# A stick-breaking attention and short-convolution layer on 8 cores: output weights split in other steps, fill pieces moved ahead of two waits, the last centring in one instruction

## Chip, cores, metric

One Trainium2 chip, all 8 cores. The time is the device time of the slowest core in microseconds. A core has TensorE (PE), VectorE (DVE), ScalarE (ACT), GpSimd (POOL), SyncE (SP, which issues the DMAs here) and DMA queues.

## What is computed

```python
proj = einsum('bsd,de->bse', x, w_in)                     # 2048 tokens, 1024 -> 8 groups of 512
b_c, c_c, h_c, z_c, q, k, v, z_a = split(proj, 8)
conv_out = silu(z_c) * (b_c * causal_depthwise_conv3(c_c * h_c))
# stick-breaking attention, 8 heads of 64, strictly causal
z = q.k / sqrt(64)
after = reverse_cumsum(softplus(z)) - softplus(z)          # over the keys
w = exp(log_sigmoid(z) - after) where s < t, else 0
attn_out = silu(z_a) * (w @ v)
sub = concat(conv_out, attn_out) @ w_out
out = layer_norm(2**0.25 * x + sub) * gain + bias
```

## The kernel before

Every core owns 256 queries: 16 tokens of each of the 16 blocks of 128. It computes keys and values of the whole sequence and everything else for its own tokens. All products are made of fp16 high and low parts: a float32 matrix is "split" by ACT into a high part (`split_high`, line 942) and by DVE into what is left (`split_low`, line 1105), and three matmuls (high by high, high by low, low by high) stand for one.

The attention runs in 24 steps, one for each block of keys and group of heads: steps 0 to 7 for the late blocks and all heads, 8 to 15 for the early blocks and the first four heads, 16 to 23 for the last four. The width of a step grows by 16 queries a head, up to 128 x 1024 elements in steps 7, 15 and 23. Step n goes round the engines like this:

- PE `scores(n)` (line 814) writes q.k into `arg`, two steps ahead (in step n - 2), after it has waited for `wt(n - 2)`, which is the last reader of that buffer.
- DVE: `hide_future` (1131), `clamp` (1138), ACT: exp and ln (987, 991), DVE: `softplus_guard` (1146). The result is `sp`.
- DVE `add_carry(n)` (1178, four small instructions on one partition; 1171 in steps 8 and 16) adds the sums over later keys that PE made in step n - 1 (`sums_of_block`, 826). Then ACT makes `sp_hi` (1000) and DVE `sp_lo` (1153).
- PE `sums_within(n)` (836, called "the mask" here) adds the cumulative sums within the block to `arg` with the triangular matrix `tri`. It needs `sp_lo(n)`. In step 23 `sp`, `sp_hi` and `sp_lo` are made in two halves.
- ACT `wt` (1009) and `wt_hi` (1018), POOL `wt_lo` (1363), and one step later PE `values(n)` (865). It also needs the low half of the value projection, taken by DVE (1115) after ACT has taken the high half (955).

All the other PE work is cut into units of 8 pieces (`unit_piece`, line 764 in the profile): projections of keys ("k"), values ("v"), convolution inputs ("c", "h"), gates, and two output units ("o", 0) and ("o", 1), which are the first half of the output projection of row tile 0. The table `FILL` says which units are filled into which steps. In step n, PE does: the mask n, then the first `early_count(n)` pieces (3, plus what `MORE_EARLY` adds; none in the last two steps), then sums(n), values(n - 1), scores(n + 2), then the rest of its pieces. Two PSUM banks, `proj0` and `proj1`, take units in turn: a unit can begin when the unit two places ahead of it has been taken out of its bank.

ACT and DVE take a finished unit at one of four places of a step (`take_place`): 0 is at the start, 1 after `sp_lo(n + 1)`, 2 after the guard of step n + 2, 3 at the end; `TAKEN_AT` names exceptions. `SPLITS` says in which step which loaded weights are split; the splits come after place 1 and before exp, ln (ACT) and guard (DVE) of step n + 2. `wo(c)` is chunk c of the output weights, 128 x 1024.

SP issues the loads in the order of `SPLITS` into a ring of four buffers, each when the load four places ahead of it has been split. The two row tiles of x, the gain and the bias come last in that ring: gain behind `wo(1)`, bias behind `wo(7)`.

After step 23, PE makes the first output products of row tile 1 (`out_piece`, line 913), with `values(23)` between them. When the last four heads have been gated and split, it adds the last two chunks to all four banks. DVE then adds the residual (1299), takes statistics (1303, 1308), centres (1313) and scales (1341); row tile 0 is scaled by ACT (1093) and POOL (1412).

Of the kernel before, what the change touches and what calls it, by code (L numbers as in the profile page):

```python
# [21 lines left out]
ALU = mybir.AluOpType  # L22
# [14 lines left out]
SUB = TILE // PART  # L37
# [26 lines left out]
G_B, G_C, G_H, G_ZC, G_Q, G_K, G_V, G_ZA = range(8)  # L64
# [6 lines left out]
NS = len(STEPS)  # L71
# [3 lines left out]
LAST_STEP = NS - 1  # L75
# [24 lines left out]
def step_of(g, b):  # L100
    return NTB - 1 - b if b >= HALF else HALF * (g + 1) + HALF - 1 - b
# [23 lines left out]
SILU_STEP = 11  # L125


def fill_steps():

    steps, u0 = [[] for _ in range(NS)], NPRE  # L130
    for units, first, last in FILL:
        pieces = [(u0 + i, k) for i in range(len(units)) for k in range(PIECES)]
        count = last - first + 1
        for s in range(count):
            steps[first + s] += pieces[len(pieces) * s // count:len(pieces) * (s + 1) // count]
        u0 += len(units)
    return steps


FILLS = fill_steps()  # L140

MORE_EARLY = {step_of(0, SUB - 1) - 2: 6}

# [3 lines left out]
def early_count(n):  # L151
    return min(len(FILLS[n]), EARLY + MORE_EARLY.get(n, 0)) if n + 2 < NS else 0

# [3 lines left out]
for _n, _pieces in enumerate(FILLS):  # L157
# [9 lines left out]

SOON = 6
TAKEN_AT = {
    ("v", 1, 0, 1): (NS - 2, 1),  # L170
    ("k", 2, 2): (1, 1),
    ("h", 0): (12, 1),
    ("c", 1): (13, 1),
# [54 lines left out]
def w_loads(group, chunk):  # L228
    return [("w", group, chunk, part) for part in range(len(PARTS))] if group in (G_V, G_K) else \
        [("w", group, chunk, None)]  # L230
# [39 lines left out]
def w(group, *chunks):  # L270
    return [load for chunk in chunks for load in w_loads(group, chunk)]


def wo(*chunks):
    return [("wo", c) for c in chunks]
# [6 lines left out]
def interleaved(*groups):  # L282
# [25 lines left out]
    10: w(G_C, 0) + w(G_H, 0),  # L308
    12: w(G_C, 1) + w(G_H, 1),
    13: w(G_C, 2) + wo(6),  # L310
    14: w(G_H, 2) + wo(2),
    15: w(G_C, 3) + wo(3),
    16: w(G_H, 3),
    17: wo(4, 5),
    18: wo(0),
    19: wo(1),
    22: wo(7),
}
SPLIT_AT = {load: slot for slot, loads in SPLITS.items() for load in loads}
# [95 lines left out]
def layer_program(nc, x_own_rows, x_own, x_blocks, w_blocks, conv_taps_in, future_in, w_out, ln_gain, ln_bias, out):  # L415
    with ExitStack() as ctx:
        def sb(name, shape, dt):
            return ctx.enter_context(nc.sbuf_tensor(name, shape, dt))

        def sem(name):  # L420
            return ctx.enter_context(nc.semaphore(name))
# [50 lines left out]
        mean_var = sb("mean_var", [PART, ROWS, 2], F32)  # L472
# [4 lines left out]
        def ring(i):  # L477
            return raw_slots[RAW_PLACE[ROW_LOADS + i][0]]

        rows, gain, bias = [ring(r) for r in range(ROWS)], ring(ROWS), ring(ROWS + 1)  # L480
# [32 lines left out]
        centred_done, first_row_scaled = sem("centred_done"), sem("first_row_scaled")  # L513
# [104 lines left out]
        def high_low_place(unit):  # L618

            kind = unit[0]  # L620
            if kind == "q":
                chunks = slice(2 * unit[1], 2 * unit[1] + 2)
                return tuple(t[:, chunks, :].rearrange("p a t -> p (a t)") for t in (q_hi, q_lo))
            if kind == "k":
                return k_hi[:, unit[2], unit[1], :], k_lo[:, unit[2], unit[1], :]
            _, g, t, half = unit
            if g == BOTH:
                return tuple(v[:, t, half, :] for v in (v_hi, v_lo))
            first = SUB - 2 - 2 * half
            return tuple(v[:, t, first:first + 2, g * HW:(g + 1) * HW] for v in (v_hi, v_lo))  # L630
# [3 lines left out]
        def _(sync):  # L634
            def load(i):
                what = LOADS[i]
                slot, _, former = RAW_PLACE[i]
                if former is not None:

                    sync.wait_ge(split_done, former + 1)  # L640
                place = raw_slots[slot]
                if what[0] == "own":
                    src, place = x_own[what[1]], place[:, 0:X_PIECE * OWN_H]
                elif what[0] == "wo":
                    src = w_out[what[1]]
                else:
                    src = x_blocks[what[1]] if what[0] == "x" else w_blocks[what[1], what[2]]
                    cols = chunks_of(what)
                    cols = slice(cols.start * PART, cols.stop * PART)
                    src, place = src[:, cols], place[:, cols]  # L650
                sync.dma_start(place, src).then_inc(landed(i)[0], 16)
# [22 lines left out]
        def _(pe):  # L674
# [37 lines left out]
            def unit_products(unit):  # L712
# [15 lines left out]
                if kind == "k":  # L728
                    _, pair, t = unit
                    hi, lo = weights(("w", G_K, pair))  # L730
                    for d in range(DCH):
                        for m, (a, b) in enumerate(((hi, xt_hi), (hi, xt_lo), (lo, xt_hi))):
                            prods.append((slice(0, BANK), a[:, d, :], b[:, t % X_TILES, d, :],
                                          d == 0 and m == 0, d == DCH - 1 and m == 2))
                    return prods
# [362 lines left out]
        def _(dve):  # L1098
            stt = nc.vector.scalar_tensor_tensor
# [183 lines left out]
            for pair in range(HP):  # L1283
                stt(out=o_gated[:, pair, :], in0=o_acc[:, pair * OWN:(pair + 1) * OWN], scalar=1.0 / P_SCALE,
                    in1=z_attn[:, HP + pair, :], op0=ALU.mult, op1=ALU.mult).then_inc(last_gated, 1)
# [24 lines left out]
            def centred(r, half):  # L1310

                cols = slice(half * BANK, (half + 1) * BANK)
                stt(out=rows[r][:, cols], in0=rows[r][:, cols], scalar=mean_var[:, r, 0:1], in1=gain[:, cols],
                    op0=ALU.subtract, op1=ALU.mult).then_inc(centred_done, 1)
# [7 lines left out]
            first, last = 0, ROWS - 1  # L1322
# [7 lines left out]
            sum_and_statistics(last, 1)  # L1330
            mean_and_variance(last)
            dve.wait_ge(var_done, last + 1)
            for half in range(2):
                centred(last, half)

            dve.wait_ge(rstd_done, last + 1)
            for half in range(2):
                cols = slice(half * BANK, (half + 1) * BANK)

                dve.wait_ge(centred_done, 2 * last + half + 1)  # L1340
                stt(out=rows[last][:, cols], in0=rows[last][:, cols], scalar=rstd[:, last:last + 1],
                    in1=bias[:, cols], op0=ALU.mult, op1=ALU.add).then_inc(last_row_done, 1)

# [115 lines left out]
```

## Time and profile before

| what | value |
|---|---|
| time, median of 2 runs | 322.38 us (321.74 to 323.01) |
| the profiled execution's own time | 323.29 us |
| its span, slowest core (core 3) | 321.6 us |
| spans of the 8 cores | 319.3 to 321.6 us |
| mean granted TensorE clock of the cores | 0.994 to 0.997 |
| busy: PE / DVE / ACT / POOL | 310.6 / 215.7 / 190.9 / 51.0 us |
| DMA | 34.19 MB, 106 GB/s on average |

The span runs from the first to the last instruction of core 3; the profiled execution took 1.7 us more than that. A row of the timeline gives start, duration, engine, line, operation, tiles and, in brackets, the idle time ahead of it and what ended it. Instructions of the same kind that follow each other are merged ("x4"). The duration of a matmul holds its way through the array: successive matmuls of 512 columns start 0.216 us apart and are shown with 0.38 us each, so the gap in time between starts says more than the gap between rows.

### The profile page before, as it was taken

How to read it: one execution, taken by the hardware profiler on the slowest of the kernel's cores; microseconds unless marked ns; L12 is line 12 of the kernel's file. 1: busy time of each engine (PE TensorE's matmuls, PEld its weight loads, DVE VectorE, ACT ScalarE, POOL GpSimd, SP SyncE). 2: the span in 40 equal slices, each digit the busy share in tenths (PEclk: the TensorE clock that was granted, in tenths of full speed). 3: DMA queues.
4: the chain of work that ended last, by engine and by line, in shares of the span. 5: the costliest groups of instructions: out<-in, count | busy, mean ns of one | idle time of the engine just before them, and what ended most of it. 6: DMA issues, size and time to landing. Idle time of an engine off the chain costs nothing.

```text
span 321.6 us, 7269 instructions; the slowest of 8 cores (319.3 to 321.6 us)
## 1 busy us (share of the span) xinstructions
PE 310.6 (97%) x3118; PEld 199.6 (62%) x3118; DVE 215.7 (67%) x352; ACT 190.9 (59%) x270; POOL 51.0 (16%) x47
## 2 busy tenths in 40 slices
PE   7999999999999999999999999999999999999991
PEld 2564647745667566558884687557857577874440
DVE  2575596567827566646458393939998879889076
ACT  4565675365645555755556389738776767777121
POOL 2000000000101120202110120224521114242203
PEclk9999999999999999999999999999999999999997
DMA  5999980155501132033042140213143231200203
GB/s 140 251 278 275 335 302 11 67 198 198 194 4 11 58 132 65 2 130 105 31 132 88 47 132 2 63 69 74 62 130 129 68 134 65 67 2 0 67 0 131
DMA packets 13568, 34.19 MB, mean 106 GB/s; under 512 B 1760, under 2 KB 6368, under 8 KB 13536
## 3 DMA queue, kind: packets, MB, share of 16 engines
q1 hardware_dynamic: 13536, 33.73, 33.0%
q8 instruction: 24, 0.39, 0.5%
q14 instruction: 8, 0.07, 0.1%
HBM read 32.68 MB, written 1.05 MB: 105 GB/s over the span
## 4 chain that ended last, share of the span: by engine, by line
PE 82%; DVE 10%; ACT 4%; issue 2%; DMA 1%; DVEq 0%; SPq 0%; ACTq 0%
PE proj L764 53%; PE arg L774 7%; PE arg L836 4%; PE arg L814 4%; PE proj L784 3%; PE o_acc L865 3%; PE arg L913 2%; PE sums L784 2%; PE o_acc L784 2%; DVE sp_lo L1153 2%; PE sums L826 1%; DVE sp L1178 1%; DMA raw<-in_w_blocks_dram 1%; DVE w_lo L1105 1%; ACT wt L1009 1%
## 5 line engine op out<-in xcount | busy, mean ns | idle before, releaser
L1363 POOL TENSOR_TENSOR wt_lo<-wt,wt_hi 128x640 f16<-128x640 f32 (+11 forms) x24 | 37.5, 1563 | 235.0 <-ACT wt_hi L1018 235.0
L764 PE MATMUL proj<-xo_hi,w_hi 128*128 128x256 f16 (+1 forms) x192 | 53.3, 278 | 0.0
L764 PE MATMUL proj<-xo_lo,w_hi 128*128 128x256 f16 (+1 forms) x192 | 53.2, 277 | 0.0
L764 PE MATMUL proj<-xo_hi,w_lo 128*128 128x256 f16 (+1 forms) x192 | 53.2, 277 | 0.0
L764 PE MATMUL proj<-w_hi,xt_hi 128*128 128x256 f16 (+1 forms) x160 | 47.1, 294 | 0.1
L764 PE MATMUL proj<-w_hi,xt_lo 128*128 128x256 f16 (+1 forms) x160 | 47.0, 294 | 0.0
L764 PE MATMUL proj<-w_lo,xt_hi 128*128 128x256 f16 (+1 forms) x160 | 47.0, 294 | 0.0
L1178 DVE SCALAR_TENSOR_TENSOR sp<-sums,sp 1x160 f32<-1x160 f32 (+10 forms) x84 | 27.6, 328 | 28.4 <-PE sums L826 27.6
L1000 ACT ACTIVATE sp_hi<-sp 128x512 f16<-128x512 f32 (+11 forms) x25 | 19.5, 783 | 38.2 <-DVE sp L1178 35.8
L764 PE MATMUL proj<-xt_hi,w_hi 128*128 128x512 f16 x96 | 36.4, 379 | 0.0
L764 PE MATMUL proj<-xt_lo,w_hi 128*128 128x512 f16 x96 | 36.4, 379 | 0.0
L764 PE MATMUL proj<-xt_hi,w_lo 128*128 128x512 f16 x96 | 36.4, 379 | 0.0
L1105 DVE SCALAR_TENSOR_TENSOR w_lo<-raw,w_hi 128x1024 f16<-128x1024 f32 (+2 forms) x31 | 33.2, 1099 | 2.5 <-ACT w_hi L942 2.4
L1009 ACT ACTIVATE wt<-arg,p_bias 128x640 f32<-128x640 f32 (+11 forms) x24 | 20.8, 865 | 17.0 <-PE arg L836 16.9
L942 ACT ACTIVATE w_hi<-raw 128x1024 f16<-128x1024 f32 (+2 forms) x31 | 28.1, 936 | 2.3 <-DMA raw<-in_w_blocks_dram 2.1
L1146 DVE SCALAR_TENSOR_TENSOR sp<-arg,sp 128x512 f32<-128x512 f32 (+11 forms) x25 | 21.9, 879 | 4.3 <-ACT sp L991 3.8
L1153 DVE TENSOR_TENSOR sp_lo<-sp,sp_hi 128x512 f16<-128x512 f32 (+11 forms) x25 | 23.5, 943 | 0.9 <-ACT sp_hi L1000 0.6
L1138 DVE TENSOR_SCALAR sp<-arg 128x512 f32<-128x512 f32 (+11 forms) x25 | 22.0, 882 | 0.8
L1115 DVE SCALAR_TENSOR_TENSOR k_all<-proj,k_all 128x512 f16<-128x512 f32 x14 | 9.7, 689 | 18.3 <-ACT k_all L955 18.1
L764 PEld LDWEIGHTS proj<-xo_hi,w_hi 128*128 128x128 f16 x192 | 18.8, 98 | 4.7 <-issue 0.9
L987 ACT ACTIVATE sp<-sp 128x512 f32<-128x512 f32 (+11 forms) x25 | 19.2, 773 | 3.5 <-DVE sp L1138 3.5
L764 PEld LDWEIGHTS proj<-xo_lo,w_hi 128*128 128x128 f16 x192 | 18.8, 98 | 3.3
(147 smaller groups left out, 585.3 us busy)
## 6 DMA issues: line engine op xcount, KB each, us to landing
raw<-in_w_blocks_dram SPq DMA_DIRECT2D x20, 512.0 KB, 4.3
raw<-in_x_blocks_dram SPq DMA_DIRECT2D x8, 512.0 KB, 5.0
raw<-in_w_out_dram SPq DMA_DIRECT2D x8, 512.0 KB, 4.3
k_all<-in_w_blocks_dram SPq DMA_DIRECT2D x8, 192.0 KB, 7.4
raw<-in_x_own_dram SPq DMA_DIRECT2D x4, 288.0 KB, 8.9
k_all<-in_w_blocks_dram SPq DMA_DIRECT2D x2, 512.0 KB, 10.7
v_all<-in_w_blocks_dram SPq DMA_DIRECT2D x2, 512.0 KB, 12.4
k_all<-in_x_blocks_dram SPq DMA_DIRECT2D x2, 512.0 KB, 14.2
```

Of the source, the lines that this page charges most:

```text
L764: last = mm(unit_banks[bank(u)][:, cols], lhs, rhs, start=start, stop=stop, skip_group_check=True)
L774: last = mm(unit_banks[bank(u)][:, cols], lhs, rhs, start=start, stop=stop, skip_group_check=True)
L784: last = mm(unit_banks[bank(u)][:, cols], lhs, rhs, start=start, stop=stop, skip_group_check=True)
L942: nc.scalar.activation(split_place(i)[0], raw_view(i), ACT.Copy, scale=split_scale(i))\
L1000: nc.scalar.activation(seen(sp_hi[:, n % 2, :], n)[:, heads, :], seen(sp[:, n % 2, :], n)[:, heads, :], ACT.Copy).then_inc(sph_done, 1)
L1009: nc.scalar.activation(seen(wt[:, :], n), seen(arg[n % 2][:, :], n), ACT.Exp, bias=p_bias[:, :], scale=1.0 / ROOT).then_inc(wt_done, 1)
L1105: stt(out=lo, in0=raw_view(i), scalar=split_scale(i), in1=hi, op0=ALU.mult, op1=ALU.subtract)\
L1138: nc.vector.tensor_scalar(seen(sp[:, n % 2, :], n)[:, heads, :], seen(arg[n % 2][:, :], n)[:, heads, :], 1.0 / ROOT, EXP_CLAMP, ALU.mult, ...
L1146: stt(out=e, in0=seen(arg[n % 2][:, :], n)[:, heads, :], scalar=1.0 / ROOT, in1=e, op0=ALU.mult, op1=ALU.max).then_inc(sp_done, 1)
L1153: nc.vector.tensor_tensor(*(seen(t[:, n % 2, :], n)[:, heads, :] for t in (sp_lo, sp, sp_hi)), ALU.subtract).then_inc(spl_done, 1)
L1178: last = stt(out=at, in0=sums_of(n - 1, slice(row, row + 1), half), scalar=CARRY_MAX, in1=at, op0=ALU.min, op1=ALU.add)
L1363: nc.gpsimd.tensor_tensor(seen(wt_lo[:, n % 2, :], n), seen(wt[:, :], n), seen(wt_hi[:, n % 2, :], n), ALU.subtract).then_inc(wtl_done, 1)
```

## The change

Four edits.

1. Two tables for PE. `LAST_AHEAD = 3` takes the first three pieces of ("o", 1) out of step 23 and puts them at the end of step 22, ahead of the last mask. `MORE_EARLY` gets step 12: two more early pieces there (of unit ("h", 0)), so five instead of three stand ahead of sums(12), values(11) and scores(14).
2. Unit ("v", 1, 0, 1) is taken at place 2 of step 21 instead of place 1 of step 22. It uses the same bank as ("o", 1).
3. The splits of `wo(2)`, `wo(3)`, `wo(5)`, `wo(0)` go one step later, that of `wo(1)` from step 19 to step 21; `wo(4)` stays. The number of splits a step, before and now: step 14: 2 and 1; 15: 2 and 2; 16: 1 and 2; 17: 2 and 1; 18 and 19: 1 and 1; 21: 0 and 1.
4. The last row tile is centred by one DVE instruction of 1024 columns instead of two of 512.

```diff
--- before.py
+++ after.py
@@ -125,6 +125,10 @@
 SILU_STEP = 11
 
 
+
+LAST_AHEAD = 3
+
+
 def fill_steps():
 
     steps, u0 = [[] for _ in range(NS)], NPRE
@@ -134,6 +138,8 @@
         for s in range(count):
             steps[first + s] += pieces[len(pieces) * s // count:len(pieces) * (s + 1) // count]
         u0 += len(units)
+    steps[LAST_STEP - 1] += steps[LAST_STEP][:LAST_AHEAD]
+    del steps[LAST_STEP][:LAST_AHEAD]
     return steps
 
 
@@ -141,7 +147,7 @@
 
 
 
-MORE_EARLY = {step_of(0, SUB - 1) - 2: 6}
+MORE_EARLY = {step_of(0, SUB - 1) - 2: 6, 12: 2}
 
 
 
@@ -167,7 +173,7 @@
 
 SOON = 6
 TAKEN_AT = {
-    ("v", 1, 0, 1): (NS - 2, 1),
+    ("v", 1, 0, 1): (NS - 3, 2),
     ("k", 2, 2): (1, 1),
     ("h", 0): (12, 1),
     ("c", 1): (13, 1),
@@ -308,12 +314,13 @@
     10: w(G_C, 0) + w(G_H, 0),
     12: w(G_C, 1) + w(G_H, 1),
     13: w(G_C, 2) + wo(6),
-    14: w(G_H, 2) + wo(2),
-    15: w(G_C, 3) + wo(3),
-    16: w(G_H, 3),
-    17: wo(4, 5),
-    18: wo(0),
-    19: wo(1),
+    14: w(G_H, 2),
+    15: w(G_C, 3) + wo(2),
+    16: w(G_H, 3) + wo(3),
+    17: wo(4),
+    18: wo(5),
+    19: wo(0),
+    21: wo(1),
     22: wo(7),
 }
 SPLIT_AT = {load: slot for slot, loads in SPLITS.items() for load in loads}
@@ -1330,14 +1337,14 @@
             sum_and_statistics(last, 1)
             mean_and_variance(last)
             dve.wait_ge(var_done, last + 1)
-            for half in range(2):
-                centred(last, half)
+            stt(out=rows[last][:, :], in0=rows[last][:, :], scalar=mean_var[:, last, 0:1], in1=gain[:, :],
+                op0=ALU.subtract, op1=ALU.mult).then_inc(centred_done, 1)
 
             dve.wait_ge(rstd_done, last + 1)
             for half in range(2):
                 cols = slice(half * BANK, (half + 1) * BANK)
 
-                dve.wait_ge(centred_done, 2 * last + half + 1)
+                dve.wait_ge(centred_done, 2 * last + 1)
                 stt(out=rows[last][:, cols], in0=rows[last][:, cols], scalar=rstd[:, last:last + 1],
                     in1=bias[:, cols], op0=ALU.mult, op1=ALU.add).then_inc(last_row_done, 1)
 
```

PE at the end of step 22 and in step 23, before: `proj0` holds unit ("o", 0), `proj1` unit ("o", 1), and the two rows into `arg1` are the last mask.

```order
L764 MATMUL proj0<-k_all,v_all 128x512 x6
L836 MATMUL arg1<-sp_hi,tri 128x512 x2
L836 MATMUL arg1<-sp_lo,tri 128x512 x2
L865 MATMUL o_acc<-wt_hi,v_all 32x240 x8
L865 MATMUL o_acc<-wt_lo,v_all 32x240 x8
L865 MATMUL o_acc<-wt_hi,v_all 32x240 x8
L764 MATMUL proj1<-w_hi,v_all 128x512
L764 MATMUL proj1<-w_lo,v_all 128x512
```

The same place in the changed kernel, whose line numbers are 7 higher from here on:

```order
L771 MATMUL proj0<-k_all,v_all 128x512 x6
L771 MATMUL proj1<-w_hi,v_all 128x512
L771 MATMUL proj1<-w_lo,v_all 128x512
L771 MATMUL proj1<-w_hi,v_all 128x512 x2
L771 MATMUL proj1<-w_lo,v_all 128x512
L771 MATMUL proj1<-w_hi,v_all 128x512
L843 MATMUL arg1<-sp_hi,tri 128x512 x2
L843 MATMUL arg1<-sp_lo,tri 128x512 x2
L872 MATMUL o_acc<-wt_hi,v_all 32x240 x8
```

Six matmuls of ("o", 1) now stand ahead of the mask: the unit has 18, and three of its eight pieces are the first six.

DVE in steps 21 and 22, before: `sp<-sums,sp` is the carry of step 23, `v_all<-proj1,v_all` the low half of unit ("v", 1, 0, 1), `w_lo<-raw,w_hi` the split of wo(7).

```order
L1153 TENSOR_TENSOR sp_lo<-sp,sp_hi 128x4x240
L1207 TENSOR_TENSOR v_all<-k_all,v_all 128x256
L1146 SCALAR_TENSOR_TENSOR sp<-arg1,sp 128x512 x2
L1178 SCALAR_TENSOR_TENSOR sp<-sums,sp 1x240 x4
L1153 TENSOR_TENSOR sp_lo<-sp,sp_hi 128x512 x2
L1115 SCALAR_TENSOR_TENSOR v_all<-proj1,v_all 128x2x256
L1105 SCALAR_TENSOR_TENSOR w_lo<-raw,w_hi 128x1024
```

And now:

```order
L1160 TENSOR_TENSOR sp_lo<-sp,sp_hi 128x4x240
L1214 TENSOR_TENSOR v_all<-k_all,v_all 128x256
L1112 SCALAR_TENSOR_TENSOR w_lo<-raw,w_hi 128x1024
L1153 SCALAR_TENSOR_TENSOR sp<-arg1,sp 128x512 x2
L1122 SCALAR_TENSOR_TENSOR v_all<-proj1,v_all 128x2x256
L1185 SCALAR_TENSOR_TENSOR sp<-sums,sp 1x240 x4
L1160 TENSOR_TENSOR sp_lo<-sp,sp_hi 128x512 x2
L1112 SCALAR_TENSOR_TENSOR w_lo<-raw,w_hi 128x1024
```

A split (wo(1)) stands ahead of the guard of step 23, and the take of the value unit ahead of its carry; both were elsewhere before.

DVE at the end of step 14, before, where `w_lo` is the split of ("h", 2)'s weights, `k_all<-raw,k_all` that of wo(2), and `v_all<-proj1,v_all` the low half of the values that step 15 needs:

```order
L1105 SCALAR_TENSOR_TENSOR w_lo<-raw,w_hi 128x1024
L1105 SCALAR_TENSOR_TENSOR k_all<-raw,k_all 128x1024
L1146 SCALAR_TENSOR_TENSOR sp<-arg0,sp 128x4x144
L1115 SCALAR_TENSOR_TENSOR v_all<-proj1,v_all 128x2x256
```

And now:

```order
L1112 SCALAR_TENSOR_TENSOR w_lo<-raw,w_hi 128x1024
L1153 SCALAR_TENSOR_TENSOR sp<-arg0,sp 128x4x144
L1122 SCALAR_TENSOR_TENSOR v_all<-proj1,v_all 128x2x256
```

One split fewer stands ahead of the value unit's low half.

## Rows read from the trace of the kernel before

**Rows 1.** The page: busy us, share of the span and instructions of each engine:

```profile
PE 310.6 (97%) x3118; PEld 199.6 (62%) x3118; DVE 215.7 (67%) x352; ACT 190.9 (59%) x270; POOL 51.0 (16%) x47
```

**Rows 2.** What PE waited for: us in total, times, longest us:

```profile
PE o_acc L865 <- DVE v_all L1115: 0.8, 1, 0.8
```

**Rows 3.** Timeline of PE, steps 11 and 12: start us, us, line, op, tiles, idle before:

```profile
189.79 0.34 PE L865 MATMUL o_acc<-wt_hi,v_all 128*32 128x176 f16 x8
...
190.06 0.37 PE L814 MATMUL arg<-q_hi,k_all 64*128 64x224 f16 x4
...
200.12 0.35 PE L865 MATMUL o_acc<-wt_hi,v_all 128*32 128x192 f16 x8
...
200.67 0.38 PE L814 MATMUL arg<-q_hi,k_all 64*128 64x240 f16 x4 [0.20 <-ACT wt L1009]
```

**Rows 4.** Timeline of PE in step 15:

```profile
234.09 0.27 PE L764 MATMUL proj<-w_hi,xt_lo 128*128 128x256 f16 x1
235.17 0.39 PE L865 MATMUL o_acc<-wt_hi,v_all 128*32 128x240 f16 x8 [0.80 <-DVE v_all L1115]
```

**Rows 5.** Timeline of DVE at the end of step 14:

```profile
232.02 1.74 DVE L1105 SCALAR_TENSOR_TENSOR k_all<-raw,k_all 128x1024 f16<-128x1024 f32 x1
233.68 0.75 DVE L1146 SCALAR_TENSOR_TENSOR sp<-arg,sp 128x576 f32<-128x576 f32 x1
234.34 0.68 DVE L1115 SCALAR_TENSOR_TENSOR v_all<-proj,v_all 128x512 f16<-128x512 f32 x1
```

**Rows 6.** Timeline of DVE, step 17:

```profile
250.88 1.31 DVE L1178 SCALAR_TENSOR_TENSOR sp<-sums,sp 1x160 f32<-1x160 f32 x4 [0.84 <-PE sums L826]
```

**Rows 7.** Timeline of all engines, PE rows around the last mask and the last values:

```profile
293.02 1.46 PE L764 MATMUL proj<-k_all,v_all 128*128 128x512 f16 x6
...
295.01 0.60 PE L836 MATMUL arg<-sp_hi,tri 128*128 128x512 f16 x2 [0.53 <-DVE sp_lo L1153]
...
304.59 0.40 PE L865 MATMUL o_acc<-wt_hi,v_all 128*32 128x256 f16 x8
```

**Rows 8.** Timeline of DVE, steps 21 and 22:

```profile
288.75 1.29 DVE L1146 SCALAR_TENSOR_TENSOR sp<-arg,sp 128x512 f32<-128x512 f32 x2
...
289.99 1.66 DVE L1178 SCALAR_TENSOR_TENSOR sp<-sums,sp 1x240 f32<-1x240 f32 x4
...
292.28 2.68 DVE L1153 TENSOR_TENSOR sp_lo<-sp,sp_hi 128x512 f16<-128x512 f32 x2 [0.63 <-ACT sp_hi L1000]
...
295.60 1.22 DVE L1105 SCALAR_TENSOR_TENSOR w_lo<-raw,w_hi 128x1024 f16<-128x1024 f32 x1
```

**Rows 9.** Timeline of ACT, steps 21 and 22:

```profile
287.06 1.14 ACT L987 ACTIVATE sp<-sp 128x512 f32<-128x512 f32 x2
...
288.10 1.13 ACT L991 ACTIVATE sp<-sp 128x512 f32<-128x512 f32 x2
...
289.63 1.06 ACT L1009 ACTIVATE wt<-arg,p_bias 128x960 f32<-128x960 f32 x1 [0.39 <-PE arg L836]
...
290.72 1.00 ACT L1018 ACTIVATE wt_hi<-wt 128x960 f16<-128x960 f32 x1
...
292.67 0.58 ACT L955 ACTIVATE v_all<-proj 128x512 f16<-128x512 f32 x1
...
293.15 1.05 ACT L942 ACTIVATE w_hi<-raw 128x1024 f16<-128x1024 f32 x1
```

**Rows 10.** Timeline of POOL: the low halves of the last weights:

```profile
291.80 2.00 POOL L1363 TENSOR_TENSOR wt_lo<-wt,wt_hi 128x960 f16<-128x960 f32 x1 [5.89 <-ACT wt_hi L1018]
298.37 2.12 POOL L1363 TENSOR_TENSOR wt_lo<-wt,wt_hi 128x1024 f16<-128x1024 f32 x1 [4.57 <-ACT wt_hi L1018]
```

**Rows 11.** DMA issues by line: KB each, median us to landing:

```profile
raw<-in_ln_gain_dram SPq DMA_DIRECT2D x1, 512.0 KB, 3.7
```

**Rows 12.** Timeline of DVE after the last statistics:

```profile
316.35 1.42 DVE L1313 SCALAR_TENSOR_TENSOR raw<-raw,mean_var 128x512 f32<-128x512 f32 x2
317.68 1.41 DVE L1341 SCALAR_TENSOR_TENSOR raw<-raw,rstd 128x512 f32<-128x512 f32 x2
```

## The prediction

> **What bounds the kernel.** I looked first at the busy shares. PE is busy for 310.6 us of a span of 321.6 us [rows 1], so only time that PE loses can be won, and the question is where it loses any. The waits of PE answer that. Five are listed; two belong to the start (a constant, and the first weights), which the change doesn't touch. The other three are one of 0.8 us for the low half of a value unit [rows 2], one of 0.20 us ahead of the scores in step 12 [rows 3] and one of 0.53 us ahead of the last mask [rows 7]. Third, the timeline shows for each of the three which chain on DVE or ACT came too late. The last piece is the tail after PE's end, where DVE works alone [rows 12].
>
> The gap between starts gives each wait its true size, since a matmul's shown duration runs on after the next could start.
> - Step 12: the scores start 0.55 us after the last group of values (200.12 to 200.67); in step 11 that turn takes 0.27 us (189.79 to 190.06) [rows 3]. PE lost 0.28 us.
> - Step 15: the values start 1.08 us after the last fill matmul (234.09 to 235.17) [rows 4]. A turn like this costs about 0.28 us otherwise (the one of rows 3 again), which leaves 0.80 us, the number of the wait.
> - Last mask: the six last matmuls of unit ("o", 0) start 0.216 us apart (1.46 us less the 0.38 us of one, over five), so PE is free at 293.02 + 6 x 0.216 = 294.31, and the mask starts at 295.01 [rows 7]. PE lost 0.70 us.
>
> **The change part by part.** All times below are on the clock of the trace before. What comes after a won stretch is earlier by it, on all engines alike, as DVE and ACT start each step from what PE hands them.
>
> *Step 12, two pieces earlier.* The wait is for `wt(12)`, which ACT makes late as the gate functions ran ahead of it; that doesn't move. Six matmuls of 288 columns now come ahead of sums, values and scores, and they don't cost more than behind them. They last longer than 0.28 us (a matmul of 256 columns alone is shown with 0.27 us [rows 4]; six of them fill at least 0.6 us), so the wait goes: **-0.28 us**. DVE gets the sums some 0.7 us later and passes that on to `sp_lo(13)`, which is wanted only in the next step, so I take nothing for it. Bounds: -0.28 to 0.
>
> *Step 14, one split fewer.* The split of wo(2) stands from 232.02 to 233.68 ahead of the guard and of the value unit's low half (234.34, 0.68 us), for which PE waits until 235.17 [rows 4, 5]. Without it, the low half is ready 1.66 us sooner, or 1.13 us if this split is worth only what an undisturbed one takes (1.22 us [rows 8], less an overlap of some 0.09 us with its neighbour). Both exceed 0.80: **-0.80 us**. Late next would be `wt(15)` for the scores or POOL's `wt_lo(14)`; both had long ended, since PE's wait had one releaser only.
>
> *Step 16, one split more.* ACT gets 0.95 us more, DVE 1.13 us. DVE had 0.84 us of idle time ahead of the next carry [rows 6], so that carry comes 0.2 to 0.3 us later, and its mask is a whole step away. Step 17 has a split fewer. Cost 0; with the cover gone it would be 0.3 us. The other splits trade places one for one. The DMA order is the same from wo(4) on: each load waits for the split four places ahead of it, a step or more before it is wanted.
>
> *Last mask.* Three pieces, six matmuls, are 6 x 0.216 = 1.29 us: PE now gets to the mask at 294.31 + 1.29 = 295.60, not 294.31. But in steps 21 and 22 the chain towards it carries more than before:
> - ACT: the high half of wo(1), 1.05 us (0.95 us to the next start), comes ahead of exp, which starts at 288.01 instead of 287.06; ln at 289.05; then the take of the value unit at 290.1 (0.58 us, 0.48 to the next start). So `wt(22)` starts at 290.56 instead of 289.63 and its high part at 291.65 instead of 290.72 [rows 9].
> - POOL starts its low part 1.08 us after that start (290.72 to 291.80): at 292.73, and ends it 2.00 us later, at 294.73 [rows 9, 10].
> - DVE: the low half of wo(1) from 288.7, guards from 289.8 (1.24 us for the two: 288.75 to 289.99), the value unit's low half from 291.0 (0.61 to the next start), carry from 291.64 to 293.30 (1.66 us), against 289.99 to 291.65 before [rows 8]. `sp_hi` has its first half by 293.2 and its second by 293.9, so `sp_lo(23)` starts at 293.3.
> - The two `sp_lo` halves took 2.68 us instead of twice 0.69 us, since they began at 292.28 while POOL was busy up to 293.80, and ended at 294.96, which is 1.16 us after POOL's end [rows 8, 10]. With POOL's end at 294.73 they end at 295.9, and the mask starts 0.05 us later, at 295.95.
>
> So PE still waits 295.95 - 295.60 = 0.35 us, against 0.70: **-0.35 us**. If ACT's and DVE's instructions don't overlap at their ends, everything is 0.25 us later and 0.1 us is won; if the halves lie free of POOL, all 0.70 us. The Trainium skill's page "SBUF — State Buffer", section "Who interferes with whom", says that a VectorE instruction with two SBUF inputs and a GpSimd one that reads SBUF exclude each other, the second blocked until the first is done. The rows agree (1.16 us after POOL's end, whenever DVE had begun), and the rule speaks against this edit: moving DVE's chain alone would win nothing, for POOL's end sets the time.
>
> Behind the mask: `wt_lo(23)` ended at 298.37 + 2.12 = 300.49 and PE wanted it at 304.59 [rows 7, 10]; the mask is at most 1 us later in this clock, so 3 us of slack are left. Unit ("o", 1) needs the bank of the value unit, free at 291.7 and wanted at 294.31: no wait. The gain's load now follows the split of wo(1), at about 289.9; it lands 3.7 us later [rows 11] and DVE wants it after the split of wo(7), at about 297.
>
> *Last centring.* Two of 512 columns take 1.33 us to the next start (316.35 to 317.68) [rows 12]. One of 1024 is not in the trace; the nearest is the split, 1.22 us [rows 8], after which the scaling has to wait for its end, a few hundredths more: 1.25 us, **-0.08 us**. Bounds: -0.15 to +0.4 us, were it as slow as a split beside POOL (1.74 [rows 5]). The skill's page "VectorE: DVE Perf Modes", section on the TRN2 errata, gives an instruction a fixed 151 cycles, by which joining two saves 0.16 us; I count less because the two already overlap at their ends (1.33 to the next start, 1.42 as shown).
>
> **Sum.** -0.28 - 0.80 - 0.35 - 0.08 = -1.51 us. The profiled execution would go from 323.29 to 321.8 us. It was 0.9 us above the median of the runs, so the median goes from 322.38 to 320.9 us.
>
> **Rivals.**
> - *The last mask costs nothing at all.* If `wt(22)` is made sooner than I worked out, POOL ends sooner and the wait goes: -0.28 - 0.80 - 0.70 - 0.08 = -1.86, 320.5 us. Against it: ACT has 1.5 us more ahead of `wt(22)`, and it waited only 0.39 us for PE there [rows 9].
> - *A wait comes back elsewhere.* The won 0.80 us of step 15 shrinks, as a later mask or scores are bound by a chain that doesn't start from PE, or the last mask wins nothing. Some 0.8 us are left: 321.6 us. For it: the masks of steps 20 to 22 come close behind their `sp_lo`. Against it: these chains start with the sums of the same step.
> - *No change.* Steps 15 and 23 both give back what they win: 322.4 us.
> - *Slower, by the last mask.* If the split of wo(1) runs beside POOL (1.74 instead of 1.22) and both `sp_lo` halves are held up as the first was (1.99 us each), the mask starts 1.8 us later, at 297.8, and PE waits 2.2 us against 0.70: +1.5 - 1.16 = +0.3 us, 322.7 us. It decides from a mask 1.86 us behind PE's arrival. Against it: POOL has one instruction in this stretch, and it can hold up one half only.
>
> **Chances.** Forecast 0.55; mask free 0.13; a wait comes back 0.2; no change 0.07; slower 0.05. The range from 319.8 to 322.6 us holds the cases up to the slower one, with half a microsecond more on either side for the spread of the runs (321.74 to 323.01), and leaves out about 2 in 10. A measurement of this kernel tells about 2%, 6.4 us, from no change; no case reaches that: faster by more 0.01, within 0.98, slower by more 0.01.
>
> **What would show it.** In the waits of PE after the change: none for the value unit in step 15 and none for `wt` in step 12; one for `sp_lo` at the last mask, of about 0.2 to 0.4 us. On DVE: `sp_lo(23)`'s first half close to 2 us long, ending about 0.5 us after POOL's `wt_lo(22)`. A wait for `sp_lo` over 0.7 us, a new wait in steps 13 to 21, or values(23) waiting for POOL would make the prediction wrong.

## The result, and the profile after

| | before | after |
|---|---|---|
| median of all runs | 348.28 us (19 runs) | 321.67 us (21 runs) |
| median where no die's clock was lowered | 323.0 us (9 runs) | 321.4 us (13 runs) |
| profiled execution / its span | 323.29 / 321.6 us | 320.86 / 319.1 us |
| PE's waits in steps 12, 15 and at the last mask | 0.20, 0.80, 0.53 us | none, none, 0.15 us |

In many runs of either kernel one die or both ran at a lower clock and took some 25 us more, which is why the first row compares badly; only the other runs are compared. Their ratio is 0.9951 (95% interval 0.9932 to 0.9970): on 322.38 us that is -1.6 us (-2.2 to -1.0). The forecast was -1.5 us, from 322.38 to 320.9. The level of 322.38 came from two runs; all nine put the kernel before at 323.0, and the changed one is at 321.4 rather than 320.9.

The profile's page gives PE's busy time, to be read against [rows 1]:

```profile
PE 308.4 (97%) x3118; PEld 198.3 (62%) x3118; DVE 214.5 (67%) x351; ACT 190.6 (60%) x270; POOL 51.0 (16%) x47
```

It is busy for 2.2 us less with the same 3118 matmuls, but little of that comes from the change. From the mask of step 6 to the start of the last scaling, PE's busy time fell by 0.3 us (184.3 to 184.0) while that stretch became 1.73 us shorter; the rest of the 2.2 us lies ahead of it, where cores and executions differ (the second profile of the same changed kernel has 310.4 us). The 0.3 us are waits that the modelled ends of matmuls hide. So the gaps between starts are the measure, not the busy time. The list of PE's waits on the changed kernel's slowest core, here in full, has two groups at the start (a constant and the first weights) and the last mask; the line of [rows 2] is gone:

```profile
PE arg L781 <- DVE w_lo L1112: 1.9, 2, 1.0
PE o_acc L880 <- POOL wt_hi L1357: 1.4, 1, 1.4
PE arg L843 <- DVE sp_lo L1160: 0.2, 1, 0.2
```

**Step 12** [rows 3]. Timeline of PE, from the last group of values(11) to the scores:

```profile
200.05 0.35 PE L872 MATMUL o_acc<-wt_hi,v_all 128*32 128x192 f16 x8
200.33 0.38 PE L821 MATMUL arg<-q_hi,k_all 64*128 64x240 f16 x4
```

It is 0.28 us from start to start instead of 0.55, and `wt` is no longer waited for.

**Steps 14 and 15** [rows 4, 5]. Timeline of DVE at the end of step 14, with one split instead of two; then PE's values:

```profile
229.28 1.75 DVE L1112 SCALAR_TENSOR_TENSOR w_lo<-raw,w_hi 128x1024 f16<-128x1024 f32 x1
230.95 0.74 DVE L1153 SCALAR_TENSOR_TENSOR sp<-arg,sp 128x576 f32<-128x576 f32 x1
231.62 0.67 DVE L1122 SCALAR_TENSOR_TENSOR v_all<-proj,v_all 128x512 f16<-128x512 f32 x1
```

```profile
233.23 0.39 PE L872 MATMUL o_acc<-wt_hi,v_all 128*32 128x240 f16 x8
```

The low half of the value unit ends at 232.29 and is wanted 0.9 us later. The start of the values after the mask of step 15 fell from 235.17 - 231.38 = 3.79 us to 233.23 - 230.31 = 2.92 us, by 0.87.

**The last mask** [rows 7 to 10]. Timelines of PE, of DVE, of ACT and of POOL:

```profile
290.80 1.46 PE L771 MATMUL proj<-k_all,v_all 128*128 128x512 f16 x6
...
292.10 0.38 PE L771 MATMUL proj<-w_hi,v_all 128*128 128x512 f16 x1
...
293.18 0.38 PE L771 MATMUL proj<-w_hi,v_all 128*128 128x512 f16 x1
293.71 0.60 PE L843 MATMUL arg<-sp_hi,tri 128*128 128x512 f16 x2 [0.15 <-DVE sp_lo L1160]
```

```profile
286.43 1.22 DVE L1112 SCALAR_TENSOR_TENSOR w_lo<-raw,w_hi 128x1024 f16<-128x1024 f32 x1
287.57 1.28 DVE L1153 SCALAR_TENSOR_TENSOR sp<-arg,sp 128x512 f32<-128x512 f32 x2
288.77 0.68 DVE L1122 SCALAR_TENSOR_TENSOR v_all<-proj,v_all 128x512 f16<-128x512 f32 x1
289.36 1.65 DVE L1185 SCALAR_TENSOR_TENSOR sp<-sums,sp 1x240 f32<-1x240 f32 x4
290.97 2.68 DVE L1160 TENSOR_TENSOR sp_lo<-sp,sp_hi 128x512 f16<-128x512 f32 x2
```

```profile
288.34 1.04 ACT L1016 ACTIVATE wt<-arg,p_bias 128x960 f32<-128x960 f32 x1
289.41 1.00 ACT L1025 ACTIVATE wt_hi<-wt 128x960 f16<-128x960 f32 x1
```

```profile
290.50 2.01 POOL L1370 TENSOR_TENSOR wt_lo<-wt,wt_hi 128x960 f16<-128x960 f32 x1 [6.81 <-ACT wt_hi L1025]
```

Six matmuls of unit ("o", 1) now stand ahead of the mask. The last of them starts at 293.18, the next could at 293.40, and the mask starts at 293.71: PE still loses 0.31 us. DVE's order is the one in the order listing of the change: split, guards, value unit, carry, and then `sp_lo` from 290.97 to 293.65. Its end is 1.14 us after POOL's end at 292.51 (before: 1.16).

**The tail** [rows 12]. Timeline of DVE:

```profile
313.75 1.28 DVE L1340 SCALAR_TENSOR_TENSOR raw<-raw,mean_var 128x1024 f32<-128x1024 f32 x1
315.15 1.42 DVE L1348 SCALAR_TENSOR_TENSOR raw<-raw,rstd 128x512 f32<-128x512 f32 x2
```

The joined instruction takes 1.28 us, and the scaling starts 0.12 us after its end: 1.40 us from start to start, where the two halves took 1.33.

**One thing that the prediction had at nothing: step 18.** Timeline of PE at the mask of step 18, first of the kernel before, then of the changed one:

```profile
258.01 0.46 PE L836 MATMUL arg<-sp_lo,tri 128*128 128x352 f16 x2
258.60 0.27 PE L764 MATMUL proj<-w_hi,xt_hi 128*128 128x256 f16 x1
```

```profile
256.07 0.46 PE L843 MATMUL arg<-sp_lo,tri 128*128 128x352 f16 x2
256.37 0.27 PE L771 MATMUL proj<-w_hi,xt_hi 128*128 128x256 f16 x1
```

From the mask's last group to the first fill matmul it is 0.59 us before and 0.30 us after. The kernel before has a mask of the same width in step 10, and there this gap is 0.30 us:

```profile
175.74 0.46 PE L836 MATMUL arg<-sp_lo,tri 128*128 128x352 f16 x2
176.04 0.38 PE L764 MATMUL proj<-xt_hi,w_hi 128*128 128x512 f16 x1
```

In its steps 17 and 19, with masks a little narrower and wider, it is 0.27 and 0.32 us. So the odd one could be seen in the trace of the kernel before. The unit that begins there needs the bank of ("h", 2), which DVE frees with `u_conv`. In the kernel before that instruction stands behind two splits:

```profile
254.81 2.35 DVE L1105 SCALAR_TENSOR_TENSOR w_lo<-raw,w_hi 128x1024 f16<-128x1024 f32 x2
257.13 0.96 DVE L1146 SCALAR_TENSOR_TENSOR sp<-arg,sp 128x768 f32<-128x768 f32 x1
258.01 0.45 DVE L1122 SCALAR_TENSOR_TENSOR u_conv<-proj,u_conv 128x288 f32<-128x288 f32 x1
```

It ends at 258.46 and PE starts at 258.60. With one split less in step 17 it ends at 255.97, ahead of 256.37:

```profile
253.23 1.22 DVE L1112 SCALAR_TENSOR_TENSOR w_lo<-raw,w_hi 128x1024 f16<-128x1024 f32 x1
254.64 0.96 DVE L1153 SCALAR_TENSOR_TENSOR sp<-arg,sp 128x768 f32<-128x768 f32 x1 [0.20 <-ACT sp L998]
255.52 0.45 DVE L1129 SCALAR_TENSOR_TENSOR u_conv<-proj,u_conv 128x288 f32<-128x288 f32 x1
```

The list of waits names no such wait for the kernel before: the mask's last matmuls are shown until 258.01 + 0.46 = 258.47, so PE doesn't look idle when `u_conv` ends at 258.46.

### The profile page after: what moved, and what is told of

It reads as the page before. It is cut to its first block, busy times and chain, and to the rows that moved or that the text cites. A ratio compares the mean times of both kernels' runs of the same rounds, so it can differ in the third digit from the quotient of the medians.

```text
span 319.1 us, 7268 instructions; the slowest of 8 cores (317.5 to 319.1 us)
## 1 busy us (share of the span) xinstructions
PE 308.4 (97%) x3118; PEld 198.3 (62%) x3118; DVE 214.5 (67%) x351; ACT 190.6 (60%) x270; POOL 51.0 (16%) x47
## 4 chain that ended last, share of the span: by engine, by line
PE 86%; DVE 7%; DMA 3%; SPq 2%; issue 1%; DVEq 0%; ACT 0%
PE proj L771 60%; PE arg L843 4%; PE arg L781 4%; PE arg L821 4%; PE o_acc L872 4%; DMA k_all<-in_w_blocks_dram 3%; PE proj L791 2%; SPq L658 2%; PE arg L920 2%; PE sums L833 2%; PE sums L791 1%; PE o_acc L791 1%; DVE sp_lo L1160 1%; DVE sp L1185 1%; DVE stats L1310 1%; DVE raw L1306 1%
```

## Experiments

All stretches are read from the profiled execution of each kernel, on its slowest core, by starts. The long one runs from the mask of step 6 (448 columns) to the start of the last scaling ([rows 12] before, the row of the tail after). It leaves out the start, which differs from core to core. A "turn" is the passage of PE from one kind of matmul to the next, measured between starts. The expectation of e9 calls that mask step 7's, which was a slip of mine. PE's rows of it, before and changed:

```profile
128.65 0.54 PE L836 MATMUL arg<-sp_hi,tri 128*128 128x448 f16 x2
127.85 0.54 PE L843 MATMUL arg<-sp_hi,tri 128*128 128x448 f16 x2
```

| kernel | long stretch, us | against the changed one |
|---|---|---|
| before | 317.68 - 128.65 = 189.03 | +1.73 |
| changed | 315.15 - 127.85 = 187.30 | |
| changed, again | 315.87 - 128.57 = 187.30 | 0.00 |
| e1, old steps 17 to 21 | 316.67 - 129.01 = 187.66 | +0.36 |
| e2, before with wo(5) moved | 318.02 - 127.60 = 190.42 | +3.12 |
| e3, no pieces ahead of the mask | 317.23 - 128.63 = 188.60 | +1.30 |
| e4, five pieces ahead | 314.66 - 127.70 = 186.96 | -0.34 |
| e5, POOL behind sp_lo(23) | 315.79 - 128.57 = 187.22 | -0.08 |
| e6, two centrings | 314.93 - 127.70 = 187.23 | -0.07 |
| e7, no early pieces in step 12 | 315.98 - 128.40 = 187.58 | +0.28 |
| e8, wo(2) in step 14 | 315.14 - 126.97 = 188.17 | +0.87 |
| e9, e4 and e6 together | 315.09 - 128.19 = 186.90 | -0.40 |

**e7, e8, e6: one edit taken back each.**

```diff
-MORE_EARLY = {step_of(0, SUB - 1) - 2: 6, 12: 2}
+MORE_EARLY = {step_of(0, SUB - 1) - 2: 6}
```

> The changed kernel without the two more early pieces of step 12. Theory: PE waits for wt(12) again; from the last group of values(11) to scores(14) 0.55 us instead of 0.28, and the stretch from the mask of step 12 to that of step 13 is 0.27 us longer. Rival (another of the edits removed this wait): 0.28 us stays.

The wait is back, with its size of 0.55 us between starts. PE's timeline:

```profile
199.86 0.35 PE L872 MATMUL o_acc<-wt_hi,v_all 128*32 128x192 f16 x8
200.41 0.38 PE L821 MATMUL arg<-q_hi,k_all 64*128 64x240 f16 x4 [0.20 <-ACT wt L1016]
```

```diff
-    14: w(G_H, 2),
-    15: w(G_C, 3) + wo(2),
+    14: w(G_H, 2) + wo(2),
+    15: w(G_C, 3),
```

> The changed kernel with wo(2) split in step 14 again and only (c, 3) in step 15. Theory: the value unit's low half is late again, PE waits 0.8 us in step 15 (values(14) start 1.08 us after the last fill matmul), and nothing else changes. Rival (the wait went since PE came later or POOL had moved): under 0.3 us.

PE's timeline shows the wait again, and it is worth 0.87 us in the stretch:

```profile
233.22 0.39 PE L872 MATMUL o_acc<-wt_hi,v_all 128*32 128x240 f16 x8 [0.81 <-DVE v_all L1122]
```

```diff
-            stt(out=rows[last][:, :], in0=rows[last][:, :], scalar=mean_var[:, last, 0:1], in1=gain[:, :],
-                op0=ALU.subtract, op1=ALU.mult).then_inc(centred_done, 1)
+            for half in range(2):
+                centred(last, half)
...
-                dve.wait_ge(centred_done, 2 * last + 1)
+                dve.wait_ge(centred_done, 2 * last + half + 1)
```

> The changed kernel with the last row tile centred in two instructions again. Theory (a scaling that waits for an instruction just ahead of it pays for the whole of it and a wake-up, while two halves hide this): from the start of the centring to the start of the scaling 1.33 us instead of 1.40, so 0.07 us won. Rival (as predicted, the joined one is cheaper, and 1.40 was a chance of that execution): 0.08 us lost, 1.48 us or more, or no difference.

DVE's timeline shows the two halves and the scaling 1.33 us after their start, against 1.40 with the joined instruction:

```profile
313.60 1.42 DVE L1320 SCALAR_TENSOR_TENSOR raw<-raw,mean_var 128x512 f32<-128x512 f32 x2
314.93 1.41 DVE L1348 SCALAR_TENSOR_TENSOR raw<-raw,rstd 128x512 f32<-128x512 f32 x2
```

**e1 and e2: the splits of step 17.** The first takes back the moves of wo(5), wo(0) and wo(1) together.

```diff
-    17: wo(4),
-    18: wo(5),
-    19: wo(0),
-    21: wo(1),
+    17: wo(4, 5),
+    18: wo(0),
+    19: wo(1),
```

> The changed kernel with wo(4) and wo(5) in step 17, wo(0) in 18, wo(1) in 19 and none in 21, as before the change. Theory (two splits in step 17 make DVE late with unit (h, 2), whose bank PE needs right after the mask of step 18; the split of wo(1) in step 21 makes wt(22) and so POOL late): the turn from that mask to the first fill matmul is again 0.59 us between starts instead of 0.30, and PE's 0.32 us at the last mask goes. The two cancel within 0.1 us. Rival (the 0.29 us at step 18 was a chance of instruction fetch, and the last mask is late by the take of the value unit): 0.30 us at step 18, and 0.3 us left at the last mask.

The wait came back larger than expected, 0.99 us between starts, and with DVE's `u_conv` named; PE's timeline:

```profile
257.23 0.46 PE L842 MATMUL arg<-sp_lo,tri 128*128 128x352 f16 x2
258.22 0.27 PE L770 MATMUL proj<-w_hi,xt_hi 128*128 128x256 f16 x1 [0.53 <-DVE u_conv L1128]
```

My 0.59 had left out that wo(3) now stands in step 16. DVE's carry starts 2.54 us after the mask of step 17 here (250.49 - 247.95), against 2.14 in the kernel before (250.88 - 248.74); its 0.84 us of idle time [rows 6] are used up, and the 0.40 us beyond them come on top of the 0.59. The last mask starts 7.00 us after that of step 22, against 7.32 (293.71 - 286.39), so its wait is gone, as expected. The balance is +0.69 - 0.32 = +0.37, measured +0.36.

This run also tells which edit makes the chain to the last mask longer. It keeps the earlier take of the value unit and has no split in step 21; DVE's timeline:

```profile
291.90 2.69 DVE L1159 TENSOR_TENSOR sp_lo<-sp,sp_hi 128x512 f16<-128x512 f32 x2
```

`sp_lo` ends 6.35 us after the start of the mask of step 22 (294.59 - 288.24), as in the kernel before (294.96 - 288.62 = 6.34); in the changed kernel it is 7.26 us (293.65 - 286.39). Of the three moved splits only that of wo(1) stands in this part of the changed kernel. So the 0.91 us are its work, and the take adds nothing. The moves of wo(5), wo(0) and wo(1) are worth 0.36 us together, after wo(3) has been moved: without them the change would have won 1.37 us instead of 1.73.

```diff
     # the kernel before
-    17: wo(4, 5),
-    18: wo(0),
+    17: wo(4),
+    18: wo(5, 0),
```

> The kernel before with nothing changed but wo(5), split in step 18 instead of 17 (ahead of wo(0)). Theory: the turn after the mask of step 18 falls from 0.59 to 0.30 us, all other waits of PE (0.80, 0.53, 0.20) stay: 0.29 us won. Rival (chance, or the earlier start of everything): it stays at 0.59 us.

The turn at step 18 fell to 0.29 us, which is the point in question. PE's timeline:

```profile
256.97 0.46 PE L836 MATMUL arg<-sp_lo,tri 128*128 128x352 f16 x2
257.26 0.27 PE L764 MATMUL proj<-w_hi,xt_hi 128*128 128x256 f16 x1
```

But the stretch became 1.39 us longer than in the kernel before, where 0.29 us less had been expected. Two splits in step 18 make the low half of a value unit late, and PE waits for it a step on, by the list of its waits:

```profile
PE o_acc L865 <- DVE v_all L1115: 2.3, 2, 1.5
```

The 2.3 us are the 0.8 of step 15 and a new wait of 1.5. What a split costs depends on what stands behind it in its step: moved out of step 17, wo(5) gave back 0.29 us there and cost 1.39 + 0.29 = 1.68 us in step 18.

**e3, e4: how far PE is behind the chain at the last mask.**

```diff
-LAST_AHEAD = 3
+LAST_AHEAD = 0
```

> The changed kernel with LAST_AHEAD = 0. Theory (the chain ACT, POOL, DVE sets the start of the last mask, whatever PE does): the mask starts 1.29 + 0.32 = 1.6 us after PE is free instead of 0.32, at the same time after the mask of step 22 as in the changed kernel, and the span is 1.3 us longer; that is longer by 0.9 us than the 0.70 us of the kernel before. Rival (the moved chain costs nothing, as in the kernel before): a wait of 0.70 us.

PE's timeline, the last matmuls of ("o", 0) and the mask:

```profile
291.58 1.46 PE L771 MATMUL proj<-k_all,v_all 128*128 128x512 f16 x6
294.49 0.61 PE L843 MATMUL arg<-sp_hi,tri 128*128 128x512 f16 x2 [1.45 <-DVE sp_lo L1160]
```

The mask starts 294.49 - 291.58 - 6 x 0.216 = 1.61 us after PE is free, and 7.32 us after that of step 22 (287.17), the same as in the changed kernel. So the pieces don't shorten the chain; they fill the wait. The split of wo(1) in step 21 had made that wait 0.9 us longer (1.61 against 0.70, and e1), and 0.9 of the 1.29 us of filling only pay for this. No run takes edit 2, the earlier take, back. By the rows of before the pieces need it: that take stood behind `sp_lo(23)`, at 294.99, and ("o", 1) uses its bank.

```diff
-LAST_AHEAD = 3
+LAST_AHEAD = 5
```

> The changed kernel with LAST_AHEAD = 5, so 11 instead of 6 matmuls of the last output unit ahead of the last mask: PE is free 2.37 us after the end of unit (o, 0) instead of 1.29. Theory: no wait at the last mask, and values(23) still don't wait (slack 4 us before, 0.8 us less now): 0.3 us less than the changed kernel, a ratio to the kernel before of 0.994. Rival (the later mask makes wt_lo(23) late for values(23), so the won time comes back there): no gain, or a wait for POOL at values(23).

The mask starts at 294.31, 0.21 us after the last piece and so on the beat of the matmuls, and the list of PE's waits has none there or at values(23); 0.34 us are won. The ratio to the kernel before is 0.9937 (0.9901 to 0.9973), which the timing alone can't tell from 0.9951.

**e5: does POOL hold up DVE?**

```diff
                 pool.wait_ge(wth_done, n + 1)
+                if n == LAST_STEP - 1:
+                    pool.wait_ge(spl_done, NS + 1)
```

> The changed kernel; POOL's wt_lo(22) also waits until sp_lo(23) is done. Theory (the two exclude each other and POOL was first): the two halves of sp_lo(23) take 1.3 us instead of 2.68, PE waits no more at the last mask, POOL's instruction takes 2.0 us again and ends close to the time at which values(22) wants it, so 0 to 0.2 us are lost there: 0.1 to 0.3 us won. Rival (sp_lo(23) is slow for a reason of its own, such as its halves or ACT's sp_hi): 2.68 us stay, the mask is as late as before, and POOL comes 1.3 us later, so values(22) wait about 1.4 us.

Timelines of DVE, then of POOL:

```profile
291.68 1.43 DVE L1160 TENSOR_TENSOR sp_lo<-sp,sp_hi 128x512 f16<-128x512 f32 x2
293.37 2.97 DVE L1112 SCALAR_TENSOR_TENSOR w_lo<-raw,w_hi 128x1024 f16<-128x1024 f32 x1 [0.26 <-ACT w_hi L949]
```

```profile
293.26 2.00 POOL L1372 TENSOR_TENSOR wt_lo<-wt,wt_hi 128x960 f16<-128x960 f32 x1 [8.87 <-DVE sp_lo L1160]
```

The two halves took 1.43 us instead of 2.68, and the wait at the mask went. Now POOL runs beside the next DVE instruction with two inputs in SBUF, the split of wo(7): that one takes 2.97 us instead of 1.22 and ends 1.08 us after POOL. Values(22) wait for POOL:

```profile
294.54 0.59 PE L843 MATMUL arg<-sp_lo,tri 128*128 128x512 f16 x2
295.32 0.39 PE L872 MATMUL o_acc<-wt_hi,v_all 128*32 128x240 f16 x8 [0.18 <-POOL wt_lo L1372]
```

It is 0.78 us between starts instead of 0.53: 0.25 us are lost there and 0.31 won at the mask. That POOL holds DVE up is shown; moving it is worth 0.08 us here.

In all these cases POOL had started first. The other order is in the trace of the changed kernel too. Timelines of DVE and POOL in step 18, then of POOL in step 20, where no DVE instruction with two inputs in SBUF runs beside it:

```profile
263.63 1.22 DVE L1112 SCALAR_TENSOR_TENSOR w_lo<-raw,w_hi 128x1024 f16<-128x1024 f32 x1
263.86 1.58 POOL L1389 TENSOR_TENSOR k_all<-k_all,v_all 128x256 f32<-128x256 f32 x1 [4.02 <-DVE v_all L1207]
```

```profile
279.73 0.73 POOL L1389 TENSOR_TENSOR k_all<-k_all,v_all 128x256 f32<-128x256 f32 x1 [3.52 <-DVE v_all L1207]
```

Here DVE keeps its 1.22 us and POOL takes 1.58 us instead of 0.73; from its start to that of POOL's next instruction it is 1.65 us (263.86 to 265.51) instead of 0.81 (279.73 to 280.54). In these rows, whichever starts second pays.

**e9 and the changed kernel once more.**

> The changed kernel with LAST_AHEAD = 5 and the last row tile centred in two instructions, so the two runs that were better than it put together. Theory (both are terms of their own): 0.34 + 0.07 = 0.41 us less than the changed kernel; from the mask of step 7 to the start of the last scaling 186.9 us, against 187.3 in the changed kernel and 189.0 in the kernel before; ratio to the kernel before 0.993. Rival (the tail gives one of them back): 187.0 us or more.

> The changed kernel itself beside e9 on the same chip. Theory: the same stretch is 187.3 us again, whatever core is the slowest, and the ratio to the kernel before is 0.995. Rival (stretches differ by a few tenths from execution to execution, so the single looks say little): a stretch that differs from 187.3 by over 0.1 us.

The stretches are 186.90 and 187.30 us. Ratios to the kernel before: e9 0.9929 (0.9903 to 0.9955), the changed one 0.9945 (0.9926 to 0.9964). e9 is the best version: 2.1 us less than before in the stretch, 0.40 less than the changed kernel, a difference that only the traces resolve.

## Why the prediction came out as it did

The terms in us, as forecast and by the traces (all between starts).

| term | forecast | measured |
|---|---|---|
| step 12 | -0.28 | -0.28 (e7) |
| step 14's split | -0.80 | -0.87 (e8) |
| steps 16 and 17 | 0 | -0.29 (gap at step 18, e2) |
| last mask | -0.35 | -0.38 (0.69 to 0.31 us) |
| centring | -0.08 | +0.07 (e6) |
| sum | -1.51 | -1.75, stretch -1.73 |

- *Step 12* was right in place and size.
- *Step 14's split* was right in mechanism and 0.07 us small: I had taken the turn from fill to values as 0.28 us, from another kind of turn; in the changed kernel it is 0.2.
- *Steps 16 and 17, "Cost 0"*, is the step that failed. I had followed the split added in step 16 and booked the one removed in step 17 as nothing, because the waits of PE named none there. There was one, of 0.29 us, for a bank that DVE frees late in that step, and the list could not show it. I should have looked at the starts after each mask. The carry of step 17 came 0.40 us later (2.54 against 2.14 us after its mask), where I had 0.2 to 0.3; in the changed kernel that cost nothing, but with two splits left in step 17 it costs those 0.40 us (e1).
- *Last mask*: the wait left was forecast at 0.35 us and is 0.31, and the chain ran as worked out: POOL's end sets it (e5), the longer chain is real (e3), and it is the split of wo(1) that makes it longer (e1). The Trainium skill's page "SBUF — State Buffer", section "Who interferes with whom", has the two engines exclude each other, and the traces agree in both orders: `sp_lo` 2.68 us beside POOL and 1.43 without it (e5), POOL's instruction 1.58 us behind a split of DVE and 0.73 without it. "Whenever DVE had begun" was more than the rows showed: before and after, DVE had begun 0.48 and 0.47 us behind POOL.
- *Centring* had the wrong sign. The size of the instruction was forecast from a split with an fp16 operand and result (1.22 us); this one has float32 throughout and took 1.28, though no run shows that the types are the reason. And I had given the wake-up "a few hundredths"; it was 0.12 us, while the second half had hidden it before. The Trainium skill's page "VectorE: DVE Perf Modes", section on the TRN2 errata, has a fixed cost in every instruction, which the prediction put at 0.16 us; the trace agrees about that (1.42 us as shown for two against 1.28 for one, 0.14 less). But the next instruction depends on this one, and it started 1.40 us after the start instead of 1.33.

The two larger errors, -0.29 and +0.15 us, partly cancel, and that is luck: the sum is nearer to the measurement than its parts deserve. Of the rivals, the mask that costs nothing did not come (e4 makes it), no wait came back elsewhere, and the slower case was far off: one `sp_lo` half was held up, not both. What stays open is the 0.1 us or so by which the wake-up behind the joined centring is longer than that behind a half; no run took that apart.

## What to carry to other kernels

A list of waits that is built on modelled matmul ends leaves out waits of a few tenths. Compare the gap between starts at the same turn of every step, at equal width where there is one; look for a wait in the step that differs. When a piece of work is moved along an in-order engine, look at what stands behind it in both steps, the old one too: the gain or loss is in the instruction that someone waits for, not in the engine's total. Before joining two instructions, look at what waits for the result right behind them: here it lost more than the join saved.

## What was not expected of the hardware

The long stretch is the same on every core and in both profiled executions: 187.29 to 187.32 us on the eight cores of the changed kernel, 187.29 to 187.31 when it was profiled again, 189.01 to 189.03 on those of the kernel before. What differs is the start: the mask of step 6 starts between 126.34 and 128.65 us on the eight cores of the kernel before, as wide as the range of its spans (319.3 to 321.6). The timed runs of one kernel spread by 1.0 to 2.7 us. So terms of 0.07 us can be told apart in single profiles of this kernel, where five rounds of timing could not separate 0.4 us.
